# Three loads at the start in another order, and the memory's norm and its root some steps later

## The chip, the cores and the metric

The kernel runs on one core of one Trainium2 chip, in float32. The metric is the time on the device in microseconds, the median of several runs. One more execution was taken with the hardware profiler; the rows below are of that one, and times inside it are counted from the start of its span.

## The reference, cut to what matters

The program is a small model: a first block on 256 tokens of 1024 channels (a mixer with short convolutions and a gated delta rule over 4 heads, cross attention on 256 memory tokens, and a layer of 16384 experts of which each token picks 16 in each of 8 heads), and then a second block of two mixers that are shifted, scaled and gated by a vector computed from a conditioning vector `c`.

```python
h = h + hybrid_mixer(rms_norm(h, norm_mix), ...)
h = h + memory_cross_attention(rms_norm(h, norm_x), rms_norm(mem, norm_mem), w_xq, w_xkv, w_xo)
h = h + peer_ffn(rms_norm(h, norm_ffn), w_pq, peer_keys, expert_u, expert_v)
...
s_lat = jax.nn.silu(c)
sh, sc, gt = jnp.split((s_lat @ w_mod[i] + b_mod[i])[:, None, :], 3, axis=-1)   # for each of two layers
```

The root mean square norm is `xf * rsqrt(mean(xf * xf) + eps) * gain`. The change touches where the norm of `mem` and the silu of `c` are computed and when their data is loaded, not what is computed.

## The kernel before, in words

Channels lie on the 128 partitions, in 8 blocks; tokens lie along the free dimension. The tokens are worked on as two tiles of 128. For each tile the function `chain(t, step)` (one on each engine) runs the mixer, the attention and the queries of the experts. After tile 0's chain the gathers begin: GpSimd fetches the picked rows of the experts (L534), VectorE takes dot products, TensorE adds up; tile 1's chain runs beside the gathers of tile 0, and the second block comes after. The order of the work is written out by hand, engine by engine; there is no planner. Engines wait for one another on semaphores only (`need`, `wait_ge`); `go` on ScalarE and VectorE issues an instruction and waits for its end. Calls of `step()` mark places in the chain, numbered from 0 on each engine, at which work of another kind is put in: on TensorE quarters of units c, h, z and of the memory's keys and values (L600) from step 9, on VectorE dot products for the modulation (L2340) from step 10.

Weights come in units of 2 MB (1024 x 512), which SyncE's queue (SP) loads into three buffers of `wring` in the order of `LOADS` (L463 to L505): q, k, v, b, c, h, z, mem_k0 and on. A buffer is loaded again once the unit in it has been multiplied. In the same queue, among the first units, stand the loads of the memory's tokens (`mem_in`, L502) and of x's second tile (`x_in1`, L505). ScalarE's own queue loads `small_w`, the rest of `const` and `c` (L1409 to L1411). GpSimd's queue waits until unit b has landed (L514), and then starts four loads of 1 MB of the modulation's weights (L518).

TensorE's order at the start of tile 0 (L860 to L902) is: unit q, the 8 columns of the logits (L873), unit k, unit v with the memory's sum over partitions between its halves (`memory_sums`, L841), unit b with, between its halves, `next_sums` (x1's sum of squares) and the sums of the squares of queries and keys (L884), then gcum (L891), gB (L893), step 9, ktok and vtok (L630 for transposes), step 10, KK and QK (L641), step 11, and NT. The outputs of these small products go to three banks in turn by the order of the list `TILES` (L108); a product must wait until the product three places before it in the list has been read (`tile_begin`). So gB waits for the reading of ss_q, ktok for ss_k, vtok for gcum, KK for gB, and QK for ktok.

ScalarE copies each unit from its bank (`qkv_in`, L1426) and applies silu after VectorE's convolution (`qkv_silu`, L1437). Inverse roots (`inverse_root`, L1226 and L1231) are exp(-0.5 ln x). Silu and these two are in different table sets; `table` (L1220) loads one when it is not the one loaded last. VectorE does the convolutions (L2037, L2041), sums over the 8 blocks (`block_sums`, L1977), the norm of the memory (L2081, 8 instructions), the products with the roots of keys and queries (L2089, L2090), the copies of gcum (L2107, L2108), and kbe, kdec, vbeta (L2138 to L2142).

Of the kernel before, what the change touches and what calls it, by code (L numbers as in the profile page):

```python
# [7 lines left out]
ALU = mybir.AluOpType  # L8
# [197 lines left out]
def build(nc, x_t, mem_t, cols_d, c_d, const_d, small_d, keys_d, units_d, grp_d, mod_d, uv_d, out_d, dbg=None):  # L206
    with ExitStack() as ctx:
# [70 lines left out]
        mem_sq = blocks(area(2048, 2048), KB)  # L278
        sq_x1 = blocks(area(2048, 1024), KB)
        mod_w = area(4096, 8192).rearrange("p (s b d) -> p s b d", s=MOD_BUFFERS, b=2)  # L280


        R = 12288
        kbe, kdec, vbeta, qdec, u_tok, T_full, v_new, wT, S_aged, intraT, egB = (heads(R + 512 * i) for i in (0, 1, 2, 3, 5, 6, 7, 8, 9, 11, 12))

# [175 lines left out]
        def _(sp):  # L461
            sp.dma_start(hA[:, :, tokens(0)], x_t[:, :, tokens(0)]).then_inc(sem("x_in0"), 16)
            for n, (t, u) in enumerate(LOADS):  # L463
# [36 lines left out]
                if n == 1:  # L500
                    sp.wait_ge(sem("w_in0"), 16)
                    sp.dma_start(mem_n, mem_t).then_inc(sem("mem_in"), 16)  # L502
                    sp.wait_ge(sem("w_in1"), 16)
                if n == 2:
                    sp.dma_start(hA[:, :, tokens(1)], x_t[:, :, tokens(1)]).then_inc(sem("x_in1"), 16)  # L505
# [33 lines left out]
        def _(pe):  # L539
# [283 lines left out]
            def chain(t, step):  # L823
# [51 lines left out]
                unit(t, "k", x, step)  # L875
                unit(t, "v", x, step, between=None if t else memory_sums)

                def qk_sums():
                    if t == 0:
                        next_sums()  # L880
                    for i, n in enumerate(("ss_q", "ss_k")):
                        need(pe, "qk_squares", 2 * t + i + 1)
                        out = tile_begin(f"{n}.{t}")
                        post(pe.matmul(out, lhsT=ones, rhs=norm2[:, 512 * i:512 * (i + 1)], start=True, stop=True), "tiles")  # L884
# [326 lines left out]
        def _(act):  # L1211
# [181 lines left out]
            def chain(t, step):  # L1393
# [12 lines left out]
                if t == 0:  # L1406
                    act.wait_ge(sem("x_in0"), 16)
                    go(act.activation(sq, h, ACT.Square), "squares")
                    act.dma_start(small_w[:], small_d).then_inc(sem("small_in"), 16)  # L1409
                    act.dma_start(const[:, CONST_FIRST:], const_d[:, CONST_FIRST:NCONST_KEPT]).then_inc(sem("const2_in"), 16)  # L1410
                    act.dma_start(silu_c, c_d).then_inc(sem("c_in"), 16)  # L1411
                    act.wait_ge(sem("const_in"), 32)
                    table("logs")
                    step()
                    tile_ready(act, "ss_x.0")
                    inverse_root(tile_ps("ss_x.0")[:, 0:P], rinv[:, 0, 0:P], 1.0 / D, "rinv", "ss_x.0")
                    act.wait_ge(sem("mem_in"), 16)
                    go(act.activation(mem_sq, mem_n, ACT.Square), "mem_squares")
                step()
# [32 lines left out]
                if t == 0:  # L1452
                    tile_ready(act, "ss_mem.0")
                    inverse_root(tile_ps("ss_mem.0")[:, 0:S], rinv_mem, 1.0 / D, "rinv_mem", "ss_mem.0")
                    act.wait_ge(sem("x_in1"), 16)
                    go(act.activation(sq_x1, hA[:, :, tokens(1)], ACT.Square), "x1_squares")
                qkv_silu(0)
                if t == 0:
                    act.wait_ge(sem("c_in"), 16)
                    go(act.activation(silu_c, silu_c, ACT.Silu), "silu_c")  # L1460
                step()
# [5 lines left out]
                step()  # L1467
                qkv_silu(2)
                step()
                if t == 0:  # L1470
                    tile_ready(act, "ss_x.1")
                    inverse_root(tile_ps("ss_x.1")[:, 0:P], rinv[:, 0, tokens(1)], 1.0 / D, "rinv_x1", "ss_x.1")
                for i, n in enumerate(("ss_q", "ss_k")):
                    tile_ready(act, f"{n}.{t}")
# [249 lines left out]
        def _(dve):  # L1724
# [254 lines left out]
            def chain(t, step):  # L1979
# [79 lines left out]
                go(V.tensor_scalar(tiny[:, 3], tiny[:, 3], 0.0, None, ALU.max))  # L2059
                if t == 0:  # L2060
                    need(dve, "mem_squares", 1)
                    block_sums(mem_sum, mem_sq)
                step()
# [6 lines left out]
                go(V.scalar_tensor_tensor(out=tiny[:, 8], in0=tiny[:, 7], scalar=-1.0, in1=tiny[:, 6], op0=ALU.mult, op1=ALU.mult), "g")  # L2070
                if t == 0:
                    need(dve, "x1_squares", 1)
                    block_sums(x1_sum, sq_x1)
                step()
                step()
                qkv_conv(2)
                if t == 0:
                    dve.wait_ge(sem("mem_in"), 16)
                    need(dve, "rinv_mem", 1)
                    for k in range(KB):  # L2080
                        last = post(V.scalar_tensor_tensor(out=mem_n[:, k], in0=mem_n[:, k], scalar=col("norm_mem", k), in1=rinv_mem,  # L2081
                                                           op0=ALU.mult, op1=ALU.mult), "mem_n")
                step()
# [19 lines left out]
                else:  # L2103
                    normed()
                    step()
                tile_ready(dve, f"gcum.{t}")
# [526 lines left out]
```

## Time and profile before

| | |
|---|---|
| runs shown | 1133.12, 1133.92, 1135.72 us |
| their median | 1133.92 us |
| the profiled execution, its own time | 1135.73 us |
| its span | 1133.9 us |
| TensorE matmul busy | 912.8 us (81%) |
| VectorE busy | 770.1 us (68%) |
| ScalarE busy | 342.5 us (30%) |
| GpSimd busy | 310.7 us (27%) |
| mean granted clock of TensorE | 0.878 |
| moved by DMA | 402.70 MB, mean 355 GB/s |

The profile's page also cuts the span into 40 slices of 28.3 us; in its lines each digit is a share in tenths, and 9 is 90% or more. In a time line each row gives start, length (of several instructions of one kind run together, from the first's start), engine, line, operation, output and inputs, their shapes, the number of instructions, and in brackets how long the engine was idle before and what ended that. PE is TensorE's matmul, PEld its weight load, DVE VectorE, ACT ScalarE, POOL GpSimd, SP SyncE; a q behind a name is the engine's queue of instructions. A matmul in float32 is two passes and is counted as two instructions.

### The profile page before, as it was taken

Reading aid. Unit: us, or ns where it says so; the run is one execution under the profiler, and the core shown is the slowest. Engines: PE = TensorE matmul, PEld = TensorE weight load, DVE = VectorE, ACT = ScalarE, POOL = GpSimd, SP = SyncE. Lnnn points to the kernel's source line nnn. Section 1 sums busy time; section 2 is a strip of 40 time slices with the busy share of each in tenths; the row PEclk is TensorE's granted clock in tenths of the full one; section 3 lists DMA queues with packets and bytes.
Section 4 is the critical chain, followed back from the end, with each engine's and each line's share of the span. In section 5 each row is a group of like instructions: output and inputs, shape, how many; then the busy total and the mean of one; then the engine's idle time right before and its main releaser. Section 6 shows DMA issues by size and latency. Waiting matters only on the chain. (4 is left out here: it accounts for less than half of the span.)

```text
span 1133.9 us, 20991 instructions
## 1 busy us (share of the span) xinstructions
PE 912.8 (81%) x8440; PEld 705.5 (62%) x8440; DVE 770.1 (68%) x2047; ACT 342.5 (30%) x824; POOL 310.7 (27%) x284
## 2 busy tenths in 40 slices
PE   8999999797687786788224356899889678999998
PEld 8998697785565474566102124687566333788887
DVE  4765655788898865866278878788777676943411
ACT  2511211136422221312011122567676022253100
POOL 0001000233444432524234544435535440000000
PEclk8999999988999797789555566899989689999999
DMA  8988697999999999999999999999999996373201
GB/s 337 423 354 331 256 414 286 414 421 422 393 414 420 420 422 423 421 423 420 428 418 421 421 421 420 419 396 420 418 412 420 421 420 249 151 315 112 75 1 37
DMA packets 51856, 402.70 MB, mean 355 GB/s; under 512 B 5808, under 2 KB 8240, under 8 KB 9392
## 3 DMA queue, kind: packets, MB, share of 16 engines
q0 software_dynamic: 40320, 293.62, 63.0%
q1 hardware_dynamic: 10432, 105.70, 22.9%
q10 hardware_dynamic: 1008, 2.06, 0.5%
q8 instruction: 66, 1.08, 0.4%
q14 instruction: 30, 0.25, 0.1%
HBM read 400.31 MB, written 1.05 MB: 354 GB/s over the span
## 5 line engine op out<-in xcount | busy, mean ns | idle before, releaser
L534 POOL DMA_INDIRECT arena<-uv_dram,arena x200 | 236.9, 1184 | 366.9 <-PE ps L798 300.6
L1932 DVE CUSTOM_DVE_ANT_0 arena<-arena 128x1024 f32<-128x1024 f32 x200 | 241.7, 1222 | 99.5 <-DMA arena<-uv_dram,arena 84.9
L798 PE MATMUL ps<-arena 128*32 128x256 f32 x1600 | 138.1, 467 | 160.2 <-DVE arena L1973 159.6
L798 PEld LDWEIGHTS ps<-arena 128*32 128x32 f32 x1600 | 48.6, 125 | 225.0 <-DVE arena L1973 190.3
L1369 ACT ACTIVATE gel<-dots 128x2 f32<-128x2 f32 x128 | 26.0, 203 | 386.0 <-DVE dots L1932 352.4
L591 PEld LDWEIGHTS ps<-xn,wring 128*128 128x128 f32 x832 | 104.6, 208 | 8.5 <-issue 5.8
L591 PE MATMUL ps<-xn,wring 128*128 128x128 f32 x832 | 107.5, 293 | 2.4 <-DMA wring<-units_dram 2.3
L1973 DVE TENSOR_SCALAR arena<-const,gel,arena 128x32 f32<-128x32 f32 x256 | 65.2, 305 | 34.8 <-ACT gel L1369 25.6
L534 POOL DMA_INDIRECT wring<-uv_dram,arena x56 | 60.7, 1084 | 87.3 <-PE ps L798 78.2
L1932 DVE CUSTOM_DVE_ANT_0 wring<-wring,arena 128x1024 f32<-128x1024 f32 x56 | 67.9, 1223 | 23.0 <-DMA wring<-uv_dram,arena 20.3
L1321 ACT ACTIVATE arena<-const,cols 128x128 f32<-128x128 f32 x248 | 75.7, 387 | 0.9
L1220 ACT ACT_TABLE_LOAD x55 | 70.6, 1283 | 17.7 <-DVEq L386 5.8
L798 PE MATMUL ps<-wring,arena 128*32 128x256 f32 x448 | 40.4, 466 | 39.3 <-DVE arena L1973 39.3
L591 PE MATMUL ps<-arena,wring 128*128 128x128 f32 x576 | 67.7, 277 | 2.6 <-issue 2.1
L591 PEld LDWEIGHTS ps<-arena,wring 128*128 128x128 f32 x576 | 65.5, 192 | 6.4 <-issue 6.3
L751 PEld LDWEIGHTS ps<-arena 128*128 128x128 f32 x496 | 61.6, 202 | 7.7 <-issue 6.4
L751 PE MATMUL ps<-arena 128*128 128x113 f32 x496 | 66.2, 289 | 0.0
L518 POOL DMA_DIRECT2D arena<-mod_dram x24 | 12.9, 541 | 170.2 <-DVE modc L2340 135.4
L2340 DVE CUSTOM_DVE_ANT_0 arena<-arena 128x1024 f32<-128x1024 f32 x48 | 56.7, 1223 | 2.1 <-DVE arena L2166 0.6
L798 PEld LDWEIGHTS ps<-wring,arena 128*32 128x32 f32 x448 | 13.8, 126 | 58.2 <-DVE arena L1973 50.9
L1112 PE MATMUL ps<-xn,arena 128*128 128x256 f32 x224 | 49.3, 379 | 0.0
L619 PE MATMUL ps<-xn,wring 128*128 128x128 f32 x384 | 48.4, 283 | 0.0
(347 smaller groups left out, 1488.3 us busy)
## 6 DMA issues: line engine op xcount, KB each, us to landing
wring<-units_dram SPq DMA_DIRECT2D x38, 2048.0 KB
arena<-mod_dram POOLq DMA_DIRECT2D x24, 1024.0 KB, 7.5
arena<-units_dram SPq DMA_DIRECT2D x9, 2048.0 KB, 8.7
arena<-uv_dram,arena POOLq DMA_INDIRECT x200
wring<-units_dram SPq DMA_DIRECT2D x2, 1024.0 KB, 7.3
hA<-x_t_dram SPq DMA_DIRECT2D x2, 512.0 KB, 7.4
arena<-mem_t_dram SPq DMA_DIRECT2D x1, 1024.0 KB, 10.9
arena<-keys_dram ACTq DMA_DIRECT2D x2, 512.0 KB, 6.8
```

The lines of the kernel that those rows point to most:

```text
L534: pool.indirect_dma_start(row(n), None, uv_d, bass.IndirectOffsetOnAxis(ap=idx[:, n:n + 1], axis=0)).then_inc(sem(f"row_in{b}"), 16)
L591: mm = pe.matmul(out[:, j * P:(j + 1) * P], lhsT=lhsT, rhs=src[:, k, :], start=(k == 0), stop=(k == KB - 1))
L619: mm = pe.matmul(out[:, g * P:(g + 1) * P], lhsT=w[:, k, g * P:(g + 1) * P], rhs=xn[:, k, tokens(t)], start=(k == 0), stop=(k == KB - 1))
L751: mm = pe.matmul(tile_ps(f"cv{b}")[:, 0:CUT], lhsT=tap_chunk[c % 3][:, i], rhs=ypad[:, b, tap:tap + CUT], start=(tap == 0), stop=(tap == C ...
L798: mm = pe.matmul(acc_ps(q)[G * c:G * (c + 1), :], lhsT=diag[:, s % 2, j, :], rhs=row(n)[:, D + 256 * c:D + 256 * (c + 1)], start=(p == 0 a ...
L1112: mm = pe.matmul(out[:, j * S:(j + 1) * S], lhsT=w[:, k, (2 * i + j) * P:(2 * i + j + 1) * P], rhs=rhs[:, k, :], start=(k == 0), stop=(k = ...
L1220: act.preload_act_table_set({"logs": "natural_log_exp_and_others"}.get(name, f"{name}_and_others"))
L1321: ins = act.activation(tap_chunk[c % 3][:, i], ident, ACT.Copy, scale=col("cv_dw", 8 * tap + b))
L1369: post(act.activation(gel[:, s % 2], dots[:, s % 2], ACT.Gelu), "gelu")
L1932: post(V.tensor_tensor_reduce(out=row(n)[:, 0:D], in0=row(n)[:, 0:D], in1=x_rep[q % 2], scale=1.0, scalar=0.0, op0=ALU.mult, op1=ALU.add, ...
L1973: post(V.tensor_scalar(diag[:, s % 2, j], cst("stack"), gel[:, s % 2, j:j + 1], gate[:, n:n + 1], ALU.mult, ALU.mult), "diag")
L2340: post(V.tensor_tensor_reduce(out=w, in0=w, in1=silu_c, scale=1.0, scalar=0.0, op0=ALU.mult, op1=ALU.add, accum_out=modc[:, m:m + 1]), "mo ...
```

## The change: what it does

SP's queue: v's weights are issued as soon as q's second half has landed, the memory's tokens when k has landed (before, the memory's tokens were issued when q's second half had landed, and v when k had). ScalarE: the load of c is issued after the memory's squares and not at the start; the memory's squares come after the logarithm of the logits' step; the memory's root, and x1's, come after the squares of queries and keys and ahead of the values' silu; c's silu comes after the values' silu. TensorE: the memory's sum over partitions moves from unit v to unit b. VectorE: the memory's sum over blocks moves behind the convolution of k and the step of g; the memory's norm moves from ahead of `normed` to behind it. x1's squares get an address of their own.

```diff
-        sq_x1 = blocks(area(2048, 1024), KB)
+        sq_x1 = blocks(area(R + 4096, 1024), KB)
 ...  SP's queue
                 if n == 1:
                     sp.wait_ge(sem("w_in0"), 16)
+                if n == 2:
+                    sp.wait_ge(sem("w_in1"), 16)
                     sp.dma_start(mem_n, mem_t).then_inc(sem("mem_in"), 16)
-                    sp.wait_ge(sem("w_in1"), 16)
-                if n == 2:
                     sp.dma_start(hA[:, :, tokens(1)], x_t[:, :, tokens(1)]).then_inc(sem("x_in1"), 16)
 ...  TensorE
-                unit(t, "v", x, step, between=None if t else memory_sums)
+                unit(t, "v", x, step)
                 def qk_sums():
                     if t == 0:
+                        memory_sums()
                         next_sums()
 ...  ScalarE
-                    act.dma_start(silu_c, c_d).then_inc(sem("c_in"), 16)
                     act.wait_ge(sem("const_in"), 32)
 ...
-                    act.wait_ge(sem("mem_in"), 16)
-                    go(act.activation(mem_sq, mem_n, ACT.Square), "mem_squares")
 ...  after ln_z
-                    tile_ready(act, "ss_mem.0")
-                    inverse_root(tile_ps("ss_mem.0")[:, 0:S], rinv_mem, 1.0 / D, "rinv_mem", "ss_mem.0")
+                    act.wait_ge(sem("mem_in"), 16)
+                    go(act.activation(mem_sq, mem_n, ACT.Square), "mem_squares")
+                    act.dma_start(silu_c, c_d).then_inc(sem("c_in"), 16)
                     act.wait_ge(sem("x_in1"), 16)
                     go(act.activation(sq_x1, hA[:, :, tokens(1)], ACT.Square), "x1_squares")
                 qkv_silu(0)
-                if t == 0:
-                    act.wait_ge(sem("c_in"), 16)
-                    go(act.activation(silu_c, silu_c, ACT.Silu), "silu_c")
 ...  after the squares of queries and keys
-                qkv_silu(2)
-                step()
                 if t == 0:
+                    tile_ready(act, "ss_mem.0")
+                    inverse_root(tile_ps("ss_mem.0")[:, 0:S], rinv_mem, 1.0 / D, "rinv_mem", "ss_mem.0")
                     tile_ready(act, "ss_x.1")
                     inverse_root(tile_ps("ss_x.1")[:, 0:P], rinv[:, 0, tokens(1)], 1.0 / D, "rinv_x1", "ss_x.1")
+                qkv_silu(2)
+                if t == 0:
+                    act.wait_ge(sem("c_in"), 16)
+                    go(act.activation(silu_c, silu_c, ACT.Silu), "silu_c")
+                step()
 ...  VectorE, after the logits' step
-                if t == 0:
-                    need(dve, "mem_squares", 1)
-                    block_sums(mem_sum, mem_sq)
 ...  after g
                 if t == 0:
+                    need(dve, "mem_squares", 1)
+                    block_sums(mem_sum, mem_sq)
                     need(dve, "x1_squares", 1)
                     block_sums(x1_sum, sq_x1)
 ...  qkv_conv(2), then before: the norm of the memory, step(), normed(); now:
+                    normed()
                     dve.wait_ge(sem("mem_in"), 16)
                     need(dve, "rinv_mem", 1)
                     for k in range(KB):
                         last = post(V.scalar_tensor_tensor(out=mem_n[:, k], in0=mem_n[:, k], scalar=col("norm_mem", k), in1=rinv_mem,
                                                            op0=ALU.mult, op1=ALU.mult), "mem_n")
                     step()
                 tile_ready(dve, f"gcum.{t}")
```

## Rows read from the trace of the kernel before

**Rows 1.** The page, busy share of DMA in 40 slices, in tenths.
```profile
DMA  8988697999999999999999999999999996373201
```

**Rows 2.** The time line, GpSimd's queue: the first modulation loads, the first gather.
```profile
35.32 2.33 POOL L518 DMA_DIRECT2D arena<-mod_dram  x4 [34.87 <-DMA wring<-units_dram]
...
215.87 0.99 POOL L534 DMA_INDIRECT arena<-uv_dram,arena  x1 [32.27 <-DVE arena L1850]
```

**Rows 3.** TensorE's waits, 46 to 215 us: waiter, releaser, us, times, longest.
```profile
PE ps L1042 <- DVEq L386: 1.1, 1, 1.1
```

**Rows 4.** The time line of TensorE, 14 to 60 us.
```profile
16.29 1.85 PE L873 MATMUL ps<-small_w,xn 128*128 128x8 f32 x16
20.42 13.64 PE L591 MATMUL ps<-xn,wring 128*128 128x128 f32 x96 [2.28 <-DMA wring<-units_dram]
...
34.34 7.31 PE L591 MATMUL ps<-xn,wring 128*128 128x128 f32 x64
...
48.02 1.16 PE L632 MATMUL ps<-const,tiny 128*128 128x128 f32 x8 [0.39 <-ACT arena L1226]
...
58.33 0.69 PE L641 MATMUL ps<-arena 128*64 128x64 f32 x16 [0.52 <-DVE arena L2139]
```

**Rows 5.** Stretches: length; PE, PEld, DVE, ACT, POOL busy; PEclk; DMA share; GB/s.
```profile
18.20:19.20 1.00, 0.00 (x0) 0.00 (x0) 1.00 (x5) 0.00 (x0) 0.00 (x0) 1.00 1.06 442
19.20:20.40 1.20, 0.00 (x0) 0.00 (x0) 1.20 (x6) 0.00 (x0) 0.00 (x0) 0.50 0.84 348
20.40:26.00 5.60, 5.58 (x26) 5.58 (x27) 2.76 (x10) 1.91 (x1) 0.00 (x0) 0.50 0.85 309
26.00:30.60 4.60, 4.60 (x43) 4.60 (x43) 2.80 (x1) 0.01 (x1) 0.00 (x0) 1.00 1.06 385
```

**Rows 6.** The time line of ScalarE, 6 to 50 us.
```profile
23.08 1.91 ACT L1418 ACTIVATE arena<-arena 128x2048 f32<-128x2048 f32 x1 [9.46 <-DMA arena<-mem_t_dram]
30.59 0.59 ACT L1426 COPY arena<-ps 128x512 f32<-128x512 f32 x1 [5.59 <-PE ps L591]
...
32.00 0.30 ACT L1451 ACTIVATE tiny<-tiny,const 128x4 f32<-128x4 f32 x1
...
38.59 1.06 ACT L1460 ACTIVATE arena<-arena 128x1024 f32<-128x1024 f32 x1
...
44.59 0.63 ACT L1437 ACTIVATE arena<-arena 128x512 f32<-128x512 f32 x1 [2.25 <-DVEq L386]
45.24 1.28 ACT L1220 ACT_TABLE_LOAD   x1
46.53 0.37 ACT L1226 ACTIVATE rinv<-ps,const 128x128 f32<-128x128 f32 x1
...
49.38 0.63 ACT L1231 ACTIVATE arena<-arena 128x512 f32<-128x512 f32 x1
```

**Rows 7.** VectorE: line L1977's three instructions (ns min/median/max), then the time line.
```profile
L1977 DVE TENSOR_REDUCE arena<-arena x3: 1910/1956/3704, 7.6 to 37.1; 128x128 f32<-128x1024 f32 x2, 128x256 f32<-128x2048 f32 x1
...
31.32 0.87 DVE L2037 TENSOR_SCALAR arena<-arena,cols 128x128 f32<-128x128 f32 x4 [2.52 <-ACTq L386]
...
36.31 0.16 DVE L2070 SCALAR_TENSOR_TENSOR tiny<-tiny 128x4 f32<-128x4 f32 x1
...
40.41 0.87 DVE L2037 TENSOR_SCALAR arena<-arena,cols 128x128 f32<-128x128 f32 x4 [1.33 <-ACTq L386]
...
44.79 3.26 DVE L2081 SCALAR_TENSOR_TENSOR arena<-arena,cols 128x256 f32<-128x256 f32 x8
50.04 0.69 DVE L2089 TENSOR_TENSOR arena<-arena 128x512 f32<-128x512 f32 x1 [1.99 <-ACT arena L1231]
```

**Rows 8.** ScalarE's DMA queue: packets, MB, share in 12 to 16 and 16 to 20 us; c's issue.
```profile
q10 hardware_dynamic: 102, 0.35, 21.4%
...
q10 hardware_dynamic: 25, 0.07, 5.0%
...
arena<-c_dram ACTq DMA_DIRECT2D x1, 512.0 KB, 12.7
```

More of the change, by code:

```diff
@@ L2076, in chain @@
                 qkv_conv(2)
[L2077 to L2082, printed above, removed]
                 step()
@@ L2104, in chain @@
                     normed()
+                    dve.wait_ge(sem("mem_in"), 16)
+                    need(dve, "rinv_mem", 1)
+                    for k in range(KB):
+                        last = post(V.scalar_tensor_tensor(out=mem_n[:, k], in0=mem_n[:, k], scalar=col("norm_mem", k), in1=rinv_mem,
+                                                           op0=ALU.mult, op1=ALU.mult), "mem_n")
                     step()
```

## The prediction

> **What bounds the kernel now.** I read the page first. Its DMA line [rows 1] stands at nines from the eighth slice (from 198 us) to the 33rd (up to 935 us): there the gathers and the other loads keep the transfers full, and work that comes later comes out later. The first gather is issued at 215.87 us [rows 2]. So a change to the first 60 us is worth what it does to that start. Who sets it? The list of TensorE's waits from 46 to 215 us [rows 3] has at most 1.1 us in one place: TensorE works through that stretch nearly without a pause, so a delay it takes on early stays with it to the first gather. That leaves the time line of the start.
>
> TensorE's time line [rows 4] has a gap before the unit k: the logits end at 18.14, k starts at 20.42, when its weights land. The granted clock falls in this gap and is 0.50 (1.2 GHz) until 26.0, then 1.00 (2.4 GHz) again [rows 5]. So k and the first matmuls of v run slowly: k ends at about 30.56 (ScalarE's copy of its result starts at 30.59 [rows 6]), 10.14 us after its start, where v and the other units take some 7.4 us (two halves of 32 passes; the second half of v and the first of b, 64 passes, take 7.31 us [rows 4]). Two later rows matter as much: at 48.02 TensorE waits 0.39 us for ScalarE (the logarithm of the queries' sums, whose bank it writes next), and at 58.33 it waits 0.52 us for VectorE's kdec (L2139) [rows 4]. At that second point TensorE has no slack left against VectorE. VectorE itself waited 1.99 us for ScalarE's key root before its k_ product at 50.04 [rows 7], and it was not idle for nothing: it had done the memory's norm, 3.26 us, just ahead, in the shade of ScalarE's roots [rows 7].
>
> All below is counted from E, the end of unit k (30.56 before), since most of what moves hangs on it.
>
> **Part 1, the loads: the gain.** Before, ScalarE's issue of c puts 512 KB on its own queue, and the memory's tokens follow k on SP's queue; after, v's weights follow k there, and the memory and x1 come when k has landed. What lies behind k on the same queue costs k little, as what lay there (the memory) landed some 2.6 us after k, at 23.08 by ScalarE's squares [rows 6]; I take 0 and keep 0.5 us either way. c shares time with k: ScalarE's queue has 21.4% of the transfer time in 12 to 16 us and 5.0% in 16 to 20 us, 0.214 x 4 + 0.050 x 4 = 1.06 us [rows 8]. So k starts at 20.42 - 1.06 = 19.36. v lands before k ends (2 MB at the 385 GB/s of [rows 5] are 5.4 us, so by 25 to 26 us), so no wait there; the memory's tokens (1 MB, 2.7 us more) by about 28, before ScalarE asks for them at E + 1.8; b's weights come behind the same bytes as before less c's, 34.87 - 1 = 33.8 [rows 2], and are asked for at E + 7.3 or later, 34 to 36. Nothing to pay.
>
> What k gains beyond its start depends on the clock. If it comes back at 26.0 whatever k does, the 1.06 us earlier work is at half speed: E is 0.53 earlier. If it never falls, k takes 7.4 us: E = 26.7, 3.86 earlier. In between, the clock falls as before at 19.2 [rows 5] and comes back sooner, because k fills the time after the fall without the gap of 19.2 to 20.4. I take the middle, E 2.2 us earlier (28.36), and keep both ends. A rule of the Trainium skill (TensorE: Matmul & The Clock Gate, Part 1) says that the gate keeps a time of its own which no kernel restarts, so that the point of a change differs from run to run; one trace cannot show that, and by it the end with no fall is a rival below.
>
> **Part 2, VectorE before the root: a loss.** Before, the memory's sums (3.70 us, the longest of the three L1977) ended at 28.80, while VectorE had nothing else to do: it then idled for 2.52 us, until the copy of k came at 31.32 [rows 7]. After, they stand behind the convolution of k and the four small steps of g. From E: copy of k done and convolution started at + 0.76, small steps done at 36.47 = + 5.91 (L2070), memory's sums + 0.04 + 3.70 = + 9.65 (their squares are ready: ScalarE's ln at + 1.74, squares 1.91, + 3.7), x1's sums + 0.04 + 1.96 (the median of L1977) = + 11.65. The convolution of v started at 40.41 = + 9.85, after 1.33 us of idling [rows 7]; now it starts at + 11.68. That is 1.83 later.
>
> **Part 3, ScalarE: tables and c.** Removed ahead of the queries' squares: the memory's root (two activations over 256 columns; the 0.63 us of one over 512 bounds each) and c's silu, 1.06; added there: the memory's squares, 1.91, and the issue of c, for which I take 0.5 us (an estimate, less than the silu's 0.63). As v's copy waits for v itself (E + 7.3) all this is covered: ln done + 1.74, memory's squares 1.95, issue 0.5, x1's squares 1.09 (as many elements as c's silu), table 1.28, silu 0.65: + 7.3 [rows 6]. After the squares (+ 10.1; copy of v 0.6, a silu and two squares at 0.65 each behind + 7.3, with their steps) comes a table load, 1.283 us [rows 6], the memory's root, x1's root (+ 13.0; it waits for sums that end at + 12.0), a second table load, to + 14.3, and then the values' silu, which needs the convolution of v: + 11.68 + 4.18 = + 15.86 (before, silu began 4.18 after the convolution: 44.59 [rows 6]). So both added table loads are hidden with 1.5 us to spare. From silu's start to the end of the keys' root it was 44.59 to 50.01, 5.42 us [rows 6]; x1's root leaves it (its logarithm 0.37 and an exponential as long at most, 0.75 with the steps) and c's silu comes in (1.09 with the step): 5.76. VectorE's k_ product so starts at + 15.86 + 5.76 + 0.03 = + 21.65, against 50.04 = + 19.48: 2.17 later from E.
>
> The Trainium skill (ScalarE: Activation LUTs, What ACT_TABLE_LOAD costs) would make it worse: it adds about 1.38 us of drain to each switch. By it two more switches would need 2.8 us more, 1.3 beyond the cover. This trace doesn't show it: the load at 45.24 follows a silu that ends at 45.22, and the next activation starts at 46.53, 0.01 us after it ends [rows 6]. I leave it out.
>
> **Part 4, the memory's norm behind the k and q products: the larger loss.** mem_n, 8 instructions, 3.26 us (3.28 with the step behind), stood before the wait for the root; now it stands between the q product and the copy of gcum, on which the bank for vtok, exp, egB and then kdec hang. Nothing is left to hide it: what VectorE waits for on the way to kdec (egB) is itself behind gcum. TensorE, without slack at kdec, takes it whole: 2.17 + 3.28 = 5.45 us later from E. At gB it would wait about 1.6 us for the queries' logarithm, at vtok 2 more, at QK the rest; these are parts of the 5.45, not on top. PE's own moves (memory_sums out of v into b, 0.4 us; the order of the sums in b) are inside the slack this makes. The address of x1's squares costs nothing: same size, same engines.
>
> **The sum.** - 2.2 + 5.45 = + 3.25 us at kdec. From there TensorE runs without waits [rows 3], so the first gather comes at about 219.1 and the whole rest is moved. The profiled execution took 1135.73 us (span 1133.9); 1139.0 of the same kind. It is as slow as the slowest of the runs shown, whose median is 1133.92; the shift goes on the median: 1137.2 us. Note that even the best start cannot win: with k at 18.14, at the logits' end, and full clock E is 25.5, 5.0 earlier, and 0.4 us of loss is left.
>
> **Rivals.** (1) Not slower: the clock does not fall before k. One mechanism: the gap of TensorE shrinks from 2.28 to 1.2 us, and the fall of the clock at 19.2, 1.06 us into the gap [rows 4, 5], is just missed. For it: k's start at 19.36 is only 0.15 us behind that fall. Against it: the logits' short passes (8 columns) stand before the gap as before. E - 3.86, sum + 1.6: 1135.5 us, within 0.2% of before. It decides if the granted clock stays at 1.00 from 18 to 22 us. (2) The start gains nothing much: c's bytes were not what delayed k, or the clock comes back at 26.0 regardless. E 0 to - 0.53: + 4.9 to + 5.5, 1139.1 us. For it: k's last bytes lag on some engine whatever else runs. (3) c is late. It is issued at E + 4.2 = 32.6 and took 12.7 us from issue to landing [rows 8]: 45.3, while silu_c asks at E + 16.5 = 44.9, and from 35.3 the four loads of POOL [rows 2] share the engines. Up to 2.5 us late, all on the path: 1137.6 to 1139.7, say 1138.9. (4) The delay is taken up later, in a stretch I hold to be without slack: 1133.9. Against it speaks [rows 1], for it only that DMA has room in the first seven slices, which a late TensorE would not use.
>
> **Chances.** Forecast 0.46 (its own range 1136 to 1138.5), rival 1 0.17, rival 2 0.14, rival 3 0.10, rival 4 0.08, and 0.05 for what I don't see. About 0.2%, 2.3 us, is what a measurement of this kernel can tell from no change; that puts the border at 1136.2. Slower: 0.38 of the forecast's share, 0.14, 0.10 = 0.62. Same: 0.08, 0.14 of rival 1, 0.05 of rival 4, 0.01 = 0.28. Faster: 0.03, 0.03 and 0.04 = 0.10. The range 1134.0 to 1140.0 holds rival 1 and rival 2 and the bounds of part 1, and leaves out most of rival 4 and a rival 2 and 3 together.
>
> **What would show it.** In the changed kernel: k's start at 19.1 to 19.6; the clock's rows from 18 to 26 us decide between forecast and rivals 1 and 2; the convolution of v 11.7 us after E with VectorE busy without a gap ahead; four table loads between E and the queries' root where two were; mem_n directly between the q product and gcum's copy, and TensorE waiting about 2 us before vtok (L630) and for kdec before QK; the first gather 3 us later. Wrong would be: TensorE not waiting at these two places, a first gather at or before 215.9, or a time that moves otherwise than that gather.

## The result and the profile after

The changed kernel takes 1137.57 us (median of 18 runs, 1135.83 to 1140.67), the kernel before 1133.99 (18 runs, 1133.04 to 1135.72): a ratio of 1.0028 [1.0022, 1.0035]. It is slower by 3.6 us. Its profiled execution took 1140.22 us (span 1138.4), 4.49 more than the profiled one of before (1135.73), so some 0.9 us of what the two traces show apart is not in the medians. The profile of before was itself of its slow executions (1.74 us above its median), and that of after still more so (2.65 us); more on that comes below.

The first gather, GpSimd's time line in the kernel after, 215 to 222 us (start, duration, engine, line, operation; in brackets the idle time before it and what ended it), answers to [rows 2]:

```profile
220.24 0.98 POOL L534 DMA_INDIRECT arena<-uv_dram,arena  x1 [32.27 <-DVE arena L1851]
```

It comes 4.37 us later than the 215.87 of before. The page's DMA line, which answers to [rows 1], reads as before from the eighth slice on:

```profile
DMA  9978797999999999999999999999999996373201
```

So the loss is made ahead of the gather and kept: 4.37 of the 4.49 us. Where it is made is seen in TensorE's time line after, 16 to 63 us, which answers to [rows 4]:

```profile
16.00 1.85 PE L873 MATMUL ps<-small_w,xn 128*128 128x8 f32 x16
19.07 21.04 PE L591 MATMUL ps<-xn,wring 128*128 128x128 f32 x160 [1.22 <-DMA wring<-units_dram]
39.95 0.60 PE L559 MATMUL ps<-arena,const 128*128 128x256 f32 x2
41.28 0.49 PE L559 MATMUL ps<-arena,const 128*128 128x128 f32 x2 [0.74 <-DVE arena L1978]
...
49.15 1.16 PE L632 MATMUL ps<-const,tiny 128*128 128x128 f32 x8 [1.60 <-ACT arena L1227]
...
56.37 0.63 PE L630 MATMUL ps<-const,arena 128*128 128x128 f32 x4 [2.05 <-DVE tiny L2107]
...
62.69 0.69 PE L641 MATMUL ps<-arena 128*64 128x64 f32 x16 [1.51 <-DVE arena L2138]
```

k starts 1.35 us earlier than at 20.42, and yet the last row, the product of queries and keys that waits for kdec (QK from here on), starts 4.36 later than at 58.33. Three waits stand where there were 0.39 and 0.52: 1.60 us for the queries' logarithm, 2.05 ahead of vtok for gcum's copy, 1.51 for kdec. (A fourth new one, 0.74 us for x1's sum at 41.28, the prediction did not name; the wait for the queries' logarithm behind it is longer and covers it.) The three are the head of TensorE's list of waits after, 16 to 220 us (waiter, releaser, us in total, times, longest), and the 1.1 us of [rows 3] still stands there for later:

```profile
PE ps L630 <- DVE tiny L2107: 2.0, 1, 2.0
PE ps L632 <- ACT arena L1227: 1.6, 1, 1.6
PE ps L641 <- DVE arena L2138: 1.5, 1, 1.5
...
PE ps L1043 <- DVEq L386: 1.1, 1, 1.1
```

The clock, stretches of after (length; PE, PEld, DVE, ACT, POOL busy; PEclk; DMA share; GB/s), against [rows 5]:

```profile
18.00:19.00 1.00, 0.00 (x0) 0.00 (x0) 1.00 (x5) 0.00 (x0) 0.00 (x0) 0.69 1.03 442
19.00:20.00 1.00, 0.93 (x4) 0.93 (x5) 1.00 (x5) 0.00 (x0) 0.00 (x0) 0.50 1.03 442
...
24.00:25.00 1.00, 1.00 (x7) 1.00 (x7) 0.00 (x0) 0.00 (x0) 0.00 (x0) 0.50 1.00 304
25.00:26.00 1.00, 1.00 (x10) 1.00 (x10) 0.00 (x0) 0.00 (x0) 0.00 (x0) 0.90 1.26 431
```

It falls in the shortened gap as in the longer one (a mean of 0.69 from 18 to 19 us, then 0.50, which is 1.2 GHz), and is back between 25 and 26 us. k takes 10.39 us to the copy of its result, 10.14 before.

ScalarE's time line after, 29 to 52 us, against [rows 6]:

```profile
29.49 0.59 ACT L1424 COPY arena<-ps 128x512 f32<-128x512 f32 x1 [16.15 <-PE ps L591]
...
33.17 0.33 ACTq L1453 DMA_DIRECT2D arena<-c_dram  x1
...
38.00 1.29 ACT L1462 ACTIVATE arena<-arena 128x512 f32<-128x512 f32 x2
40.62 1.28 ACT L1221 ACT_TABLE_LOAD   x1 [1.33 <-PE ps L559]
41.92 0.47 ACT L1227 ACTIVATE arena<-ps,const 128x256 f32<-128x256 f32 x1
...
43.60 1.28 ACT L1221 ACT_TABLE_LOAD   x1
45.38 0.63 ACT L1435 ACTIVATE arena<-arena 128x512 f32<-128x512 f32 x1 [0.49 <-DVEq L386]
46.04 1.06 ACT L1472 ACTIVATE arena<-arena 128x1024 f32<-128x1024 f32 x1
47.12 1.28 ACT L1221 ACT_TABLE_LOAD   x1
48.41 0.69 ACT L1227 ACTIVATE arena<-ps,const 128x512 f32<-128x512 f32 x1
...
50.51 0.63 ACT L1232 ACTIVATE arena<-arena 128x512 f32<-128x512 f32 x1
```

VectorE's after, 30 to 56 us, against [rows 7]:

```profile
30.23 0.88 DVE L2038 TENSOR_SCALAR arena<-arena,cols 128x128 f32<-128x128 f32 x4 [7.98 <-ACTq L386]
...
35.50 5.72 DVE L1978 TENSOR_REDUCE arena<-arena 128x256 f32<-128x2048 f32 x2
41.26 0.88 DVE L2038 TENSOR_SCALAR arena<-arena,cols 128x128 f32<-128x128 f32 x4
...
51.24 0.69 DVE L2083 TENSOR_TENSOR arena<-arena 128x512 f32<-128x512 f32 x1 [5.64 <-ACT arena L1232]
...
52.70 3.26 DVE L2102 SCALAR_TENSOR_TENSOR arena<-arena,cols 128x256 f32<-128x256 f32 x8
55.87 0.15 DVE L2106 COPY tiny<-ps 128x4 f32<-128x4 f32 x1
```

VectorE idles 5.64 us before the k_ product, then does the 3.26 us of norm while TensorE waits for the copy of gcum behind it.

### The profile page after: what moved, and what is told of

Read it like the earlier page. It is cut to its first block and busy times, and to the rows that moved or that the text cites. A ratio compares the mean times of both kernels' runs of the same rounds, so it can differ in the third digit from the quotient of the medians.

```text
span 1138.4 us, 20991 instructions
## 1 busy us (share of the span) xinstructions
PE 909.8 (80%) x8440; PEld 702.9 (62%) x8440; DVE 771.4 (68%) x2047; ACT 344.2 (30%) x826; POOL 313.6 (28%) x284
## 5 line engine op out<-in xcount | busy, mean ns | idle before, releaser
L534 POOL DMA_INDIRECT arena<-uv_dram,arena x200 | 239.6, 1198 | 361.8 <-PE ps L798 296.7
L591 PEld LDWEIGHTS ps<-xn,wring 128*128 128x128 f32 x832 | 105.2, 210 | 6.7 <-issue 5.0
L619 PEld LDWEIGHTS ps<-xn,wring 128*128 128x128 f32 x384 | 46.2, 199 | 5.2 <-issue 4.9
L619 PE MATMUL ps<-xn,wring 128*128 128x128 f32 x384 | 49.3, 286 | 0.0
```

The lines of the kernel that those rows point to most:

```text
L534: pool.indirect_dma_start(row(n), None, uv_d, bass.IndirectOffsetOnAxis(ap=idx[:, n:n + 1], axis=0)).then_inc(sem(f"row_in{b}"), 16)
L591: mm = pe.matmul(out[:, j * P:(j + 1) * P], lhsT=lhsT, rhs=src[:, k, :], start=(k == 0), stop=(k == KB - 1))
L619: mm = pe.matmul(out[:, g * P:(g + 1) * P], lhsT=w[:, k, g * P:(g + 1) * P], rhs=xn[:, k, tokens(t)], start=(k == 0), stop=(k == KB - 1))
```

## The experiments

E is the end of unit k, read at ScalarE's copy of it less 0.03 us, as in the prediction: 30.56 before, 29.46 after. All times in us; "gather" is the first one; the ratio is against the kernel before on the same chip, whose medians were 1134.07 (runs of experiments 1, 2, 4 and 5), 1133.87 (3, 6, 7 and 8) and 1134.08 (9 and 10). "(u)": with no wait there, QK is read as gather less 157.55, the distance that all kernels with the wait keep to 0.01.

```
                          k    E      QK        QK-E   gather  profiled  median (runs)   ratio
before                  20.42 30.56  58.33     27.77  215.87  1135.73   1133.99 (18)
after                   19.07 29.46  62.69     33.23  220.24  1140.22   1137.57 (18)  1.0028 [1.0022, 1.0035]
1 norm back             19.27 28.10  58.00     29.90  215.56  1134.20   1134.29 (11)  1.0001 [0.9992, 1.0010]
2 only c late           19.31 26.73  55.64(u)  28.91  213.19  1132.52   1132.46 (11)  0.9988 [0.9979, 0.9997]
3 gap filled            19.18 26.56  59.68(u)  33.12  217.23  1136.01   1136.04 (11)  1.0021 [1.0012, 1.0029]
4 short memory sums     18.96 28.06  61.66     33.60  219.21  1137.68   1138.01 (5)   1.0039 [1.0025, 1.0053]
5 c at the start        20.73 30.82  63.98     33.16  221.54  1141.12   1139.99 (5)   1.0053 [1.0039, 1.0066]
6 c's silu behind       19.17 28.28  60.34(u)  32.06  217.89  1135.86   1136.28 (12)  1.0019 [1.0010, 1.0028]
7 loads only            19.51 29.82  58.60     28.78  216.15  1136.12   1136.12 (9)   1.0023 [1.0013, 1.0032]
8 v behind memory       19.02 26.44  55.19     28.75  212.74  1131.70   1132.26 (11)  0.9987 [0.9978, 0.9995]
9 c's silu in a gap     18.86 26.28  53.35(u)  27.07  210.90  1128.93   1130.29 (6)   0.9967 [0.9955, 0.9979]
10 and the gap filled   18.94 26.25  53.20(u)  26.95  210.75  1130.47   1130.11 (5)   0.9964 [0.9950, 0.9978]
```

**Experiment 1: the memory's norm back ahead of the k and q products.** From the kernel after:

```diff
                 qkv_conv(2)
+                if t == 0: (the wait, need(rinv_mem) and the eight mem_n instructions)
                 step()
 ...
                     normed()
-                    (the same)
                     step()
```

> The changed kernel with one part undone: the memory's norm (8 instructions, 3.26 us) stands ahead of the k and q products again, all else as changed. Theory (the norm is on VectorE's path from the products to kdec, and TensorE takes that path whole): the norm fits into the 5.64 us that VectorE waited for the keys' root, so the product for k starts where it started in the changed kernel, gcum's copy 3.28 us sooner, TensorE waits 0 instead of 2.0 us at L630, and the first gather and the time are 3.3 us less than the changed kernel: about 1134.3 us, ratio to before 1.0000 to 1.0010. Rival (the loss is the two added table loads and c's silu on ScalarE, the norm only fills time that TensorE would have waited anyway): under 1 us less, 1136.6 us or more.

QK comes 29.90 after E, where it came 33.23: 3.33 us from E, and the wait at vtok is gone. Of these 0.17 us stand already at the k_ product (E + 21.61 for + 21.78); the norm itself is the other 3.16. TensorE's time line of this kernel, 48 to 59 us:

```profile
48.69 3.74 PE L619 MATMUL ps<-xn,wring 128*128 128x128 f32 x32
52.26 1.04 PE L630 MATMUL ps<-const,arena 128*128 128x128 f32 x8
53.13 3.74 PE L619 MATMUL ps<-xn,wring 128*128 128x128 f32 x32
56.80 0.69 PE L641 MATMUL ps<-arena 128*64 128x64 f32 x16
58.00 0.69 PE L641 MATMUL ps<-arena 128*64 128x64 f32 x16 [0.52 <-DVE arena L2139]
```

The eight passes of L630 go through in one piece, where the kernel after has four, 2.05 us of waiting, and four. The median is 3.28 us under after, as expected, and is that of before: what is left of the change, 2.13 later from E and E itself earlier, comes out at nothing.

**Experiment 2: the kernel before with c alone issued late**, behind the memory's squares; everything else as before:

```diff
-                    act.dma_start(silu_c, c_d).then_inc(sem("c_in"), 16)
 ...
                     go(act.activation(mem_sq, mem_n, ACT.Square), "mem_squares")
+                    act.dma_start(silu_c, c_d).then_inc(sem("c_in"), 16)
```

> The kernel before with one edit: the load of c is issued after the memory's squares and not at the start. Theory (c's bytes share the engines with k's weights; that is all the gain of the change's loads): k starts at 19.1 to 19.6 instead of 20.42 and ends 0.5 to 1.1 us earlier when the clock falls for the same 6.8 us, up to 3.9 us earlier when it doesn't fall; c lands by 38 us, in time for its silu; the time falls by 0.5 to 2.2 us, 1131.8 to 1133.5. Rival (k is late because the memory's tokens or a lagging engine hold it, and v behind k was what helped): k starts at 20.2 or later and the time does not move by more than 0.3 us.

k starts at 19.31, 1.1 us earlier, by c alone. In this profile the clock does not fall at all, as its stretches show (columns as above), and E is 26.73:

```profile
18.00:19.00 1.00, 0.12 (x2) 0.02 (x1) 1.00 (x6) 0.00 (x0) 0.00 (x0) 1.00 0.84 352
19.00:20.00 1.00, 0.69 (x6) 0.69 (x7) 1.00 (x5) 0.00 (x0) 0.00 (x0) 1.00 0.26 107
```

TensorE then waits for the weights of v and of b, TensorE's time line, 19 to 40 us:

```profile
19.31 7.41 PE L591 MATMUL ps<-xn,wring 128*128 128x128 f32 x64 [1.20 <-DMA wring<-units_dram]
27.54 3.84 PE L591 MATMUL ps<-xn,wring 128*128 128x128 f32 x32 [0.81 <-DMA wring<-units_dram]
...
36.50 3.84 PE L591 MATMUL ps<-xn,wring 128*128 128x128 f32 x32 [1.12 <-DMA wring<-units_dram]
```

So v's weights, issued only when k has landed, come late once k is not slow; whether their earlier issue is worth anything is tested in experiment 8. The median is 1.6 us under before, within what I expected.

**Experiment 3: the changed kernel with the gap before k filled** by five products of a constant matrix (each two passes of 128 columns, into a bank that nobody reads):

```diff
+                if t == 0:
+                    products_of(ones, 5)
                 unit(t, "k", x, step)
```

> The changed kernel with five products of a 128 x 128 tile with itself (no use is made of them) put on TensorE between the logits and unit k, where it waits 1.2 us for k's weights. Theory (what the start gains hangs on whether the granted clock falls in that gap; 6.8 us at 0.50 in the changed kernel's profile, 3.4 or none in others): the clock stays at 1.00 from 16 to 30 us, k takes 7.4 us and ends at 26.5 to 26.8, QK still starts 33.2 us after k's end (59.7 to 60.1 instead of 62.69), the first gather comes at 217.2 to 217.6, and the time is 1134.3 to 1136.0 us, with runs closer together. Rival (the clock falls anyway, since it goes by the short logits products before the gap): E and the time stay at 28 to 29.5 and 1137.5 us.

Its stretches, columns as above:

```profile
18.00:19.00 1.00, 1.00 (x11) 1.00 (x11) 1.00 (x6) 0.00 (x0) 0.00 (x0) 1.00 0.99 426
19.00:20.00 1.00, 1.00 (x12) 1.00 (x11) 1.00 (x5) 0.00 (x0) 0.00 (x0) 1.00 1.07 459
```

The clock stays at 1.00, k takes 7.38 us, and E is 26.56, 2.9 earlier than after; QK is 33.12 behind E, as in after. The gather gains 3.01 us against after, and the profiled execution 4.21; the median only 1.53. (1.20 of the 4.21 lie behind the gather; that stretch took between 918.0 and 920.0 us in the twelve profiles, whatever the start.) The runs of this kernel lie within 1.77 us of each other, those of the kernel after within 4.84. Both would follow if the clock falls for a different stretch, or not at all, in different executions of the kernel after. The profiles bear half of this out: the kernels after, 1, 4 and 6 are one program up to E, and k took 10.39, 8.83, 9.10 and 9.11 us in them. The runs without a trace don't show their clock, so that their spread comes from it is argued.

**Experiment 4: VectorE's share of part 2 taken away.** The memory's sum over blocks is left out (one block is copied in its place, so the memory's root is of other numbers and so is the output):

```diff
-                    block_sums(mem_sum, mem_sq)
+                    go(V.tensor_copy(mem_sum, mem_sq[:, 0]), "block_sums")
```

> The changed kernel with the memory's sum over its 8 blocks (3.70 us on VectorE) left out but for the first block, which is copied (about 0.3 us); the memory's norm is then computed from that block alone. Theory (these sums delay the convolution of v by 1.8 us): x1's sums wait for ScalarE's squares, the convolution starts at E + 9.9 or earlier (copy of v done at + 7.8) instead of + 11.8, the values' silu is then bound by ScalarE's table loads (+ 14.2) or the convolution (+ 14.1), and kdec is 1.6 to 1.9 us earlier from E; time 1135.7 to 1136.0 us. Rival (ScalarE's order alone sets the keys' root): no change, 1137.5 us.

The expected gain did not come: QK is 33.60 behind E, 0.37 later than in after, though the convolution of v now starts at 36.52, E + 8.5, where it was E + 11.8. ScalarE's time line, 36 to 50 us, says why:

```profile
36.60 1.29 ACT L1462 ACTIVATE arena<-arena 128x512 f32<-128x512 f32 x2
39.23 1.28 ACT L1221 ACT_TABLE_LOAD   x1 [1.33 <-PE ps L559]
...
42.21 1.28 ACT L1221 ACT_TABLE_LOAD   x1
43.50 0.63 ACT L1435 ACTIVATE arena<-arena 128x512 f32<-128x512 f32 x1
45.00 1.06 ACT L1472 ACTIVATE arena<-arena 128x1024 f32<-128x1024 f32 x1 [0.87 <-DMA arena<-c_dram]
```

The first table load still waits 1.33 us for TensorE's sum of the memory, which stands in the middle of unit b whatever VectorE does. So the values' silu starts 15.44 after E instead of 15.92: 0.48 of gain. Then c is not there, and 0.87 us of waiting more than eat that. (c took 13.1 us from issue to landing here, the longest of all profiles; after the 12.0 us of experiment 3 it would have been in time.) Three limbs (VectorE's sums, ScalarE's two switches, the landing of c) end within a microsecond of each other at this point, and taking away the first was worth nothing: 1138.01 us, where I had expected 1135.7 to 1136.0.

**Experiment 5: the changed kernel with c issued at the start again**, the place of the issue alone undone:

```diff
                     act.dma_start(const[:, CONST_FIRST:], const_d[:, CONST_FIRST:NCONST_KEPT]).then_inc(sem("const2_in"), 16)
+                    act.dma_start(silu_c, c_d).then_inc(sem("c_in"), 16)
 ...  behind the memory's squares
-                    act.dma_start(silu_c, c_d).then_inc(sem("c_in"), 16)
```

> The changed kernel with c's load issued at the start again, as in the kernel before. Theory (c's bytes are what the change took away ahead of k): k starts at 20.1 to 20.5 and the time is 0.5 to 2 us more than the changed kernel, 1138.1 to 1139.6 us. Rival (the early issue of v, in place of the memory's tokens, is what moved k): k starts at 19.1 to 19.4 as in the changed kernel, time 1137.6 us.

k starts at 20.73, 1.66 later than in after; QK - E is unchanged (33.16); the median is 2.4 us over after, more than the 2 us that I had expected at most; the gather of the profile shows 1.30 of it, and the rest is not shown. c's place is what k's start gains, and all of it: with c early and v's issue early k starts no earlier than before. The idle time ahead of k says the same: 2.28 and 2.62 us in the two kernels with c early, 0.68 to 1.22 in the eight with c late and the gap not filled.

**Experiment 6: c's silu behind everything** (behind the copy of b, with a table load of its own ahead of it):

```diff
                 qkv_silu(2)
-                if t == 0:
-                    act.wait_ge(sem("c_in"), 16)
-                    go(act.activation(silu_c, silu_c, ACT.Silu), "silu_c")
 ...
                 signal(act, "bT")
+                if t == 0:
+                    table("silu")
+                    act.wait_ge(sem("c_in"), 16)
+                    go(act.activation(silu_c, silu_c, ACT.Silu), "silu_c")
```

> The changed kernel with c's silu (1.06 us) moved on ScalarE from behind the values' silu to behind the roots of queries and keys and b's copy, with the two table loads that it needs there. Theory (c's silu stands on the path to the keys' root, 1.09 us, and behind b's copy it fits into the 4.55 us that ScalarE waits for gcum): gB, vtok and QK come 1.1 us earlier from E (QK at E + 32.1 instead of + 33.2), time 1136.3 to 1136.7 us. Rival (the path is VectorE's alone): no change, 1137.6 us.

QK - E falls from 33.23 to 32.06: 1.17, the silu's 1.06 with its step, all of it on the path. The median is 1.29 us under after (1136.28). The wait for the queries' logarithm falls from 1.60 to 0.43, and QK no longer waits, because TensorE reaches it late for a new reason: the clock falls behind the vtok wait. A stretch of this kernel, columns as above:

```profile
56.00:57.00 1.00, 1.00 (x7) 1.00 (x6) 0.96 (x2) 0.42 (x1) 0.00 (x0) 0.50 0.59 246
```

The 32 passes of L619 there take 5.36 us instead of 3.74.

**Experiment 7: the changed order of SP's loads and of c in the kernel before**, and nothing moved on ScalarE, VectorE and TensorE:

```diff
                     sp.wait_ge(sem("w_in0"), 16)
-                    sp.dma_start(mem_n, mem_t).then_inc(sem("mem_in"), 16)
-                    sp.wait_ge(sem("w_in1"), 16)
                 if n == 2:
+                    sp.wait_ge(sem("w_in1"), 16)
+                    sp.dma_start(mem_n, mem_t).then_inc(sem("mem_in"), 16)
 ...  and c behind the memory's squares, as in experiment 2
```

> The kernel before with the loads in the changed order (v behind q's second half, the memory's tokens when k has landed, c after the memory's squares) and everything else where it was. Theory (the memory's work moved because its data comes later; left where it was it blocks): the memory lands at 26.5 to 27.5, its sums hold VectorE until 32 to 33 and the convolution of k starts 2 us late, c lands at about 41.6 and holds ScalarE ahead of v's copy, and QK is about 3 us later from E than before (+ 30.5 to + 31.5 against + 27.8): time 1135.5 to 1138. Rival (the order of the loads is a gain by itself): 1132 to 1133.5 us.

I had expected QK at E + 30.5 to 31.5; it came at E + 28.78, 1.0 behind before's. The memory lands late (its squares start at 27.04), c is issued at 28.98 behind them, and c's silu, ScalarE's time line of this kernel, comes 9.05 after E where it came 8.03:

```profile
38.87 1.06 ACT L1460 ACTIVATE arena<-arena 128x1024 f32<-128x1024 f32 x1 [0.98 <-DMA arena<-c_dram]
```

The late memory itself costs VectorE its sums just ahead of the convolution of k (this starts at 32.80, E + 3.0), and that delay is taken up before the values; only c's is left. By the median the loads without the moved work are slower than before by 0.23%, 2.25 us. The profile shows 1.0 of them from E; as this profile's gather is only 0.28 later than the one in before's slow profile, the rest is not shown. The rival, that the order of the loads is a gain by itself, is out.

**Experiment 8: experiment 2 with v issued without waiting for k**, the memory ahead of it as before:

```diff
                     sp.dma_start(mem_n, mem_t).then_inc(sem("mem_in"), 16)
-                    sp.wait_ge(sem("w_in1"), 16)
                 if n == 2:
+                    sp.wait_ge(sem("w_in1"), 16)
```

> The kernel before with c's load after the memory's squares (as in e2_c_late_only, 1132.46 us) and v's weights issued directly behind the memory's tokens, without the wait for k's landing. Theory (in e2_c_late_only v's weights came 0.81 us and b's 1.12 us late for TensorE, because v is issued only when k has landed and the engines run dry for a moment): v no longer waits, b waits under 1 us, QK comes 0.8 to 1.9 us sooner than in e2_c_late_only (55.14 or a little later by the clock), time 1130.6 to 1131.7 us. Rival (b's and v's waits are bytes, not the idle moment, or the path at QK is VectorE's and ScalarE's): 1132.2 to 1132.6 us.

No wait for the weights of v or b is left, k starts at 19.02 and the memory is in time (squares at 21.56). c is late again, by 0.62 us at its silu, 9.01 after E; QK comes 28.75 after E. The median is experiment 2's (1132.26 against 1132.46): the rival's figure came and not the 1130.6 to 1131.7 that I expected. In the profile QK is 0.45 us sooner than in experiment 2, where 0.8 to 1.9 was forecast.

**Experiments 9 and 10: c's silu moved into the idle time behind the squares of queries and keys** (experiment 8 and this; 10 also fills TensorE's gap, with four products):

```diff
                 qkv_silu(0)
-                if t == 0:
-                    act.wait_ge(sem("c_in"), 16)
-                    go(act.activation(silu_c, silu_c, ACT.Silu), "silu_c")
 ...
                     go(act.activation(blocks(norm2[:, 512 * i:512 * (i + 1)], 4), qkv[:, 4 * i:4 * i + 4, :], ACT.Square), "qk_squares")
+                if t == 0:
+                    act.wait_ge(sem("c_in"), 16)
+                    go(act.activation(silu_c, silu_c, ACT.Silu), "silu_c")
```

> The kernel of e10_v_behind_memory with c's silu moved on ScalarE from ahead of v's copy to behind the squares of queries and keys, where ScalarE waits 2.25 us for the convolution of v and the same table set is loaded. Theory (in that kernel c's landing, 0.62 us, and its silu, 1.06 us, delay v's copy, and TensorE has 0.39 + 0.51 us of waits for ScalarE and VectorE at gB and QK): v's copy starts at about 34.9 instead of 36.54, both waits vanish, QK is 0.5 to 0.9 us sooner, then TensorE is the bound: time 1131.3 to 1131.9 us against 1132.26. Rival (nothing on ScalarE was on the path): 1132.3 us.

> The same with four products of no use put on TensorE between the logits and unit k (0.9 us of the 1.0 us that it waits there). Theory (they keep the granted clock at 1.00 through the gap in each run; without them it falls in some): the runs lie closer together (within 1.2 us) and their median is 0 to 1 us under the kernel without them: 1130.8 to 1131.6 us. Rival (the clock falls no more often here than with them): the same median within 0.2 us.

ScalarE's time line of experiment 9, 34 to 40 us:

```profile
36.06 1.29 ACT L1463 ACTIVATE arena<-arena 128x512 f32<-128x512 f32 x2
37.38 1.06 ACT L1466 ACTIVATE arena<-arena 128x1024 f32<-128x1024 f32 x1
39.61 0.63 ACT L1437 ACTIVATE arena<-arena 128x512 f32<-128x512 f32 x1 [1.17 <-DVEq L386]
```

The silu sits in what was 2.25 us of idle time ahead of the values' silu [rows 6], no longer waits for c, and 1.17 us are left. QK comes 27.07 after E, 0.70 less than before and 1.68 less than in experiment 8 (I had expected 0.5 to 0.9 of it), and TensorE waits neither for the queries' logarithm nor for kdec. The medians are 1130.29 and 1130.11 us: 3.8 to 4.0 us under before, 7.3 to 7.5 under after, the best of this study, and about 1 us under the range I had given for 9. The filled gap adds nothing that can be told (0.2 us), as its rival had it, and there was none to win in the profile of experiment 9, whose clock did not fall.

## Why the prediction was right, and where it was not

Forecast 1137.2 us and slower; measured 1137.57 and slower. The steps, from E, in the prediction's order:

```
                                     predicted       measured (after)
k's start                            19.36           19.07
E                                    28.36           29.46; 26.3 to 29.8 in the others with c late
convolution of v starts              E + 11.68       + 11.80
values' silu                         E + 15.86       + 15.92
k_ product on VectorE                E + 21.65       + 21.78
QK                                   E + 33.22       + 33.23
spare of the two added switches      1.5             0.49
first gather                         219.1           220.24
```

**Part 4, the norm: right.** 3.28 predicted; 3.33 by experiment 1, of which 3.16 are the norm's own. The three waits of TensorE stand where and as long as they were named (1.6 at gB, about 2 at vtok, the rest at QK).

**Parts 2 and 3: right as a sum, thin inside.** 2.17 predicted; 2.13 measured in experiment 1 (29.90 less 27.77) and 2.30 at the k_ product of after (21.78 less 19.48). c's silu is on the path with 1.09 predicted and 1.17 measured (experiment 6). The step that failed is the sentence that both added table loads are hidden with 1.5 us to spare. I let the first load start when the squares end; the wait for TensorE's memory sum stands ahead of it in the program, so it stood idle for 1.33 us first, and 0.49 was left. It changed no term of the sum, because VectorE's sums ended last all the same; it changed what the terms mean. The 1.83 of part 2 is not a price that can be had back by making those sums cheap (experiment 4), as two other limbs end right beside them. The drain that the Trainium skill (ScalarE: Activation LUTs, What ACT_TABLE_LOAD costs) adds to each switch is not to be seen here either: the load at 47.12 starts 0.02 us after the silu ahead of it ends, takes 1.28 us, and the next activation starts 0.01 us after it. By its figure two switches more would need about 2.8 us, an estimate, and with 0.49 of cover the values' silu would come over 2 us late; it came 0.06 after its forecast.

**Part 1, the start: right; the clock's term was mis-sized.** k's start gains 1.35 for 1.06 predicted; 0.29 of that is that the logits, too, start earlier in this profile (16.00 for 16.29), and the idle time ahead of k shrinks by the 1.06 to the hundredth. By experiments 2 and 5 it is c that gains it. E I put 2.2 us earlier; in the profile it is 1.10. The profiles hold three cases: k takes 10.1 to 10.4 us (before, after, 5, 7), 8.8 to 9.1 (1, 4, 6), and 7.3 to 7.4 (2, 3, 8, 9, 10), with the clock at 0.50 for most of k, for a smaller part of it, and never. The profiles of before and after were both caught in the slow one. The forecast's 2.2 was a middle between ends; the runs show a choice among three values, with E earlier by 1.1, by some 2.4, or by 4. The Trainium skill (TensorE: Matmul & The Clock Gate, Part 1) has the gate on a time of its own, so that the same point of a kernel meets it differently; the traces agree as far as they go: the kernels after, 1, 4 and 6 are the same up to E and k took 10.39 us in one and 8.83 to 9.11 in the others, and gaps of 1.20 us ahead of k saw the clock fall in experiment 1 and not in experiment 2.

With the slow case this profile's loss is 5.46 - 1.10 = 4.36 at QK. The median's 3.58 lies between that and what the two faster cases would give (3.1 and 1.5), as it would if executions differ so; but before's executions may differ in the same way, and the traces can't show it for runs that weren't profiled. So that the time came within 0.4 us of the forecast is in part luck: 5.45 from E was worked out and 5.46 measured, but the 2.2 taken off it was only the middle of a range, and what the medians need there is 1.88 (5.46 - 3.58).

**The rivals.** (1), no fall of the clock: it exists, as experiment 3 made it, and gives 1136.04 instead of 1135.5: still slower, by 0.21% [0.12, 0.29]. (2), a start that gains nothing: wrong for k's start, and its "back at 26.0 regardless" is near what the one profile of after shows. (3), c late: c landed at 33.17 + 12.7 = 45.87 and its silu began at 46.04, so it missed the path by 0.17 us at most; in experiments 4, 7 and 8 it was late by 0.87, 0.98 and 0.62, and in 1 and 3 it was in time by 1.27 and 0.77. It was a closer thing than its 0.10. (4), taken up later: wrong, the distance from QK to the gather is 157.54 in before, 157.55 in after.

## What to carry to other kernels

When a piece of work is moved, name what it hid behind at the old place and look for idle time of the same engine at the new one: the norm was free in the shade of ScalarE's roots and cost its full 3.3 us one wait further on, while c's silu, put into idle time that the trace had shown all along, brought 2 us of the final 4. A small transfer on another queue is not small if it runs beside the weights that the matmuls are waiting for; issue it behind them, but then follow it to its reader. And where several engines meet at one point, write down the spare of each with its waits in program order, not by durations alone: the one with the most work may not be the one worth shortening.

## What was not expected of the hardware

- A fall of the clock has a price that differs between executions of nearly the same start: 2.7 to 3.0, 1.4 to 1.7 or 0 us for unit k, behind idle gaps of 0.7 to 2.6 us that follow passes of 8 columns. Products of 128 columns in the gap kept it at 1.00 in both profiles that had them.
- The waits that a change makes can lower the clock themselves: in experiments 3 and 6, behind 1.50 and 0.43 us at gB and 2.05 at vtok, it was 0.50 at about 55 us, and 32 passes took 5.36 us for 3.74. In after and in experiments 4 and 5, with waits of 1.5 to 2.0 and of 2.05 us at the same places, it stayed at 1.00. Where it fell it lengthened the way to QK little or not at all, since TensorE would have waited there for VectorE as it does after (1.51).
- The transfer of c, 512 KB, took 9.8 to 13.1 us from issue to landing beside the weights (twelve profiles), and issued at the start it delayed unit k by 1.1 us (20.42 for 19.31) and 1.7 us (20.73 for 19.07).
- The table loads among activations took 1.28 us each; where the engine had nothing to wait for, the next activation began 0.01 to 0.02 us behind them (34.63, 40.62 and 47.12 in the kernel after).
